# Token blocks of 128, 128, 256, 256 and 256 + 32 in place of 128, 256, 256, 256 and 128 + 32

**Profiler page.** One profiled execution on the slowest core, in us unless ns is written; L12 is line 12 of the kernel. 1 busy time (PEld: TensorE's weight loads), 2 busy tenths in 40 slices (PEclk: granted clock), 3 DMA queues, 4 the chain that ended last, 5 costly groups with the idle time before them and its releaser, 6 DMA issues. The chain is left out here.

```text
span 3858.6 us, 51050 instructions
## 1 busy us (share of the span) xinstructions
PE 2985.7 (77%) x17733; PEld 1921.7 (50%) x17733; DVE 2780.8 (72%) x5655; ACT 1439.9 (37%) x3929; POOL 1262.9 (33%) x1135
## 2 busy tenths in 40 slices
PE   6857668978888897859688897767687977866676
PEld 5846456655535564537346574544244644432221
DVE  2324887567889788668888796778687784786676
ACT  3212443234365354324453453233442352333232
POOL 0011222122334432323344433334335432434443
PEclk8878778988889998979789998888888789889888
DMA  5377756899989999999999999999899799999998
GB/s 160 125 276 289 280 214 253 317 380 359 408 343 385 386 413 417 409 360 414 361 366 399 416 417 394 418 374 392 334 342 410 312 374 399 410 419 421 413 421 332
DMA packets 262995, 1380.68 MB, mean 358 GB/s; under 512 B 33913, under 2 KB 70521, under 8 KB 126402
## 3 DMA queue, kind: packets, MB, share of 16 engines
q0 software_dynamic: 152064, 1107.36, 70.9%
q1 hardware_dynamic: 110674, 270.07, 18.8%
HBM read 1345.64 MB, written 32.70 MB: 357 GB/s over the span
## 5 line engine op out<-in xcount | busy, mean ns | idle before, releaser
L2077 POOL DMA_INDIRECT ring<-in_uv_dram,expert_id x1056 | 1222.3, 1157 | 2547.6 <-PE acc L2316 1306.0
L2203 DVE CUSTOM_DVE_ANT_0 ring<-ring,h_tile 128x1024 f32<-128x1024 f32 x1056 | 1277.7, 1226 | 368.4 <-DMA ring<-in_uv_dram,expert_id 333.2
L2316 PE MATMUL acc<-ring,diag 128*128 128x512 f32 (+1 forms) x2472 | 1312.0, 673 | 290.3 <-ACT diag L2281 217.4
L2316 PEld LDWEIGHTS acc<-ring,diag 128*128 128x128 f32 (+1 forms) x2472 | 490.0, 209 | 899.4 <-issue 498.2
L2102 DVE SCALAR_TENSOR_TENSOR y_dve<-ring,weights,y_dve 128x1024 f32<-128x1024 f32 x429 | 550.1, 1282 | 42.3 <-ACT weights L2269 25.3
L2263 ACT ACTIVATE acts<-dots 128x2 f32<-128x2 f32 x528 | 107.2, 203 | 983.1 <-DVE dots L2203 981.1
L816 PE MATMUL front<-hT,weights_in 128*128 128x257 f32 (+6 forms) x1600 | 309.5, 351 | 33.2 <-DVE hT L1582 25.6
L1163 PE MATMUL front<-h2T,weights_in 128*128 128x256 f32 (+2 forms) x1280 | 265.0, 365 | 64.6 <-DMA weights_in<-in_w_all_dram 63.2
L816 PEld LDWEIGHTS front<-hT,weights_in 128*128 128x128 f32 (+2 forms) x1600 | 266.8, 192 | 88.7 <-DVE hT L1582 28.8
L1163 PEld LDWEIGHTS front<-h2T,weights_in 128*128 128x128 f32 x1280 | 230.9, 209 | 116.2 <-issue 93.5
L2281 ACT ACTIVATE diag<-ident,weights 128x128 f32<-128x128 f32 x593 | 221.7, 391 | 108.7 <-PE acc L2316 81.9
(11 more groups left out here) (332 smaller groups left out, 3491.1 us busy)
## 6 DMA issues: line engine op xcount, KB each, us to landing
weights_in<-in_w_all_dram SPq DMA_DIRECT2D x340, 512.0 KB, 9.1
ring<-in_uv_dram,expert_id POOLq DMA_INDIRECT x1056, 13.0
s_unit<-score_rows SPq DMA_DIRECT2D x66, 128.0 KB, 10.4
score_rows<-score_out SPq DMA_DIRECT2D x64, 128.0 KB, 8.6
sub_keys<-in_sub_keys_dram SPq DMA_DIRECT2D x5, 1024.0 KB, 18.9
h_tile<-in_final_g_dram SPq DMA_DIRECT2D x9, 512.0 KB, 7.9
x_rows<-in_x_dram SPq DMA_DIRECT2D x8, 512.0 KB, 11.4
x_rows<-x_rows SPq DMA_DIRECT2D x8, 512.0 KB, 7.8
```

What stands on the lines that cost most here:

```text
L2077: e.indirect_dma_start(out=self.ring[:, kk % RING, :], out_offset=None, in_=self.i["uv"], in_offset=bass.IndirectOffsetOnAxis(ap=self.idx[ ...
L2203: n = e.tensor_tensor_reduce(part, part, self.hrow[:, m % 2, :], 1.0, 0.0, ALU.mult, ALU.add, self.dot[:, z, k:k + 1])
L2316: z = e.matmul(self.acc[0:n, d, :], self.diag[:, (at - 1) % 4, 0:n], self.ring[:, kk % RING, D + d * 512:D + (d + 1) * 512], start=first, ...
```

**Timings so far.**

- median of three runs: 3854.05 us (3846.96 to 3860.27)
- the profiled execution: 3860.35 us, span 3858.6 us
- busy: PE 77%, VectorE 72%, ScalarE 37%, GpSimd 33%
- bytes moved: 1380.68 MB, mean 358 GB/s
- of these the gathers (software queue): 1107.36 MB
- expert gathers: 1056, mean 13.0 us from issue to landing
- weight pieces: 340 of 512 KB

**Task.**

```python
h = rms_norm(x); proj = h @ w_in + b_in
att = sliding_window_attention(q, k, v, sinks)          # window 128, 8 query heads, 2 kv heads
rw, wkv_t, _ = rwkv7_time_mix(proj[..., OFF_B:OFF_GATE], wkv0, shift0, lp)   # a recurrence over tokens
x = x + (gate_a * (att @ w_up_a) + gate_b * (rw @ w_up_b)) @ w_o
h2 = rms_norm(x)
# peer_ffn, per token, for each of 8 heads:
s = (h2 @ w_query) against sub_keys                     # 2 x 128 scores
idx, gate = the best 16 of the 16 x 16 pairs            # out of 16384 experts
y += sum over 16 of gate * gelu(expert_u[idx] . h2) * expert_v[idx]
x = rms_norm(x + y)
```

**Change tried.** The blocks hold 1, 1, 2, 2 and 2 tiles, the last with the 32 decode tokens. `FETCHED`, the slots by which the blocks are to be ready, is given anew. A consequence in `owner` is that its `GROWING` pattern (7 of 8 accumulations on VectorE in the first slots) is no longer used, since block 1 is not larger than block 0. Buffers are laid out anew for a widest block of 288 tokens and for three row tiles in the last block, the candidate list of the pairs shares memory with the one-hot table, and VectorE waits for the first row buffer before it writes it a second time in the third row tile.

```diff
-BLOCK_TILES = (1, 2, 2, 2, 1)
+BLOCK_TILES = (1, 1, 2, 2, 2)
...
-NX = max(max(BLOCK_TILES) * P, LT + TS)
+NMAX = max(BLOCK_TILES) * P
+NX = max(NMAX, LT + TS)
+NPIECE = max(BLOCK_TILES[-1] + 1, max(BLOCK_TILES))
...
-FETCHED = (0, 48, 172, 298, 430)
+FETCHED = (0, 36, 110, 238, 366)
...
-        self.cand = sb("cand", P, TOPK * TOPK)
...
+        self.cand = self.hot[:, 0, :, :].rearrange("p a b -> p (a b)")
...
-            self.xr = s1("x_rows", P, 2, D)
+            self.xr = s1("x_rows", P, NPIECE, D)
...
-            self.sst = s1("score_out", P, 2, 2, 2, NKEY)
+            self.sst = s1("score_out", P, 2, NPIECE, 2, NKEY)
...
                 e.wait_ge(self.q_root, m + 1)
+                if tl >= 2:
+                    e.wait_ge(self.q_turned, 2 * (m - 1))
+                    e.wait_ge(self.rows_out[tl - 2], 32 * stored_rows(tl - 2, q))
```

More of the change, by code:

```diff
@@ L60 @@
 NSLOT = NU * SLOTS
+ATT_END = (2 * G * 2 + 2 * G + 2 * G) * WIN + 5 * 2 * G + 8
+ROPE_END = ATT_END + 2 * P + 7 * NX + 2 * TS + NSHIFT * (1 + NB) + 8
 def last(q):
@@ L412, in buffers @@
         self.sinks = sb("sinks", P, NQ)
-        self.within = sb("within", P, NX + TS)
+        self.within = sb("within", P, NMAX + TS)
         self.par = sb("pair_par", P, NP4, 5)
@@ L481, in buffers @@
                         self.cs = s2("rope_cs", P, 2, NX)
-                        s2("space_0", P, 672)
+                        s2("space_0", P, ATT_END - (KT + 1 + 2) * (1 + NX) - NSHIFT * NB - 2 * NX)
                         self.krow = s2("k_rows", P, 2, P)
@@ L514, in buffers @@
                     s1("el_" + n, P, NP4 * NX) for n in ("dec", "a", "kk", "t0", "t1", "cum"))
-                s1("space_1", P, 1256)
                 self.w2a2 = s1("w2a2", LW + LA, NP4, P)
                 self.g2 = s1("g2", LG, NP4, P)
+                s1("space_1", P, max(2, ROPE_END + G * NX - 6 * NP4 * NX - 2 * NP4 * P))
                 self.lmask = s1("level_masks", P, LEVELS + 1, P)
@@ L526, in buffers @@
             self.r1, self.nsa, self.apt = (big("ch_" + n) for n in ("r1", "nsa", "apt"))
-            big("space_2")
+            s1("space_2", P, 2 * NP4 * NX - 3 * NP4 * P)
             self.araw = big("ch_araw")
@@ L557, in buffers @@
             s1 = lambda n, *s, dt=F32: self.sb(a, n, list(s), dt)
-            self.xr = s1("x_rows", P, 2, D)
+            self.xr = s1("x_rows", P, NPIECE, D)
             self.h = s1("h_rows", P, 2, D)
             self.g2row = s1("g2_row", P, D)
-            s1("space_3", P, 520)
+            s1("space_3", P, (2 * NP4 + 2 + G) * NX + KT * (1 + NX) - (NPIECE + 3) * D)
             self.qcol = s1("col2", P, 3, 2)
@@ L1565, in front_dve @@
         ch.settle()
-        for lo, hi, every in ((0, NX, CH), (NX, NX + TS, NS)):
+        for lo, hi, every in ((0, NMAX, CH), (NMAX, NMAX + TS, NS)):
             ch(e.memset(self.within[:, lo:hi].rearrange("p (c w) -> p c w", w=every)[:, :, 0], 0.0))
@@ L1707, in front_dve @@
             e.wait_ge(self.el_act, 8 * q + 4)
-            starts = self.within[:, NX - prompt(q):NX - prompt(q) + N]
+            starts = self.within[:, NMAX - prompt(q):NMAX - prompt(q) + N]
             for l in range(NP4):
@@ L2138, in keys_second @@
             e.sem_inc(self.si_by, 1)
-            ch(e.tensor_tensor(self.cand[:].rearrange("p (a b) -> p a b", a=TOPK),
+            ch(e.tensor_tensor(self.cand.rearrange("p (a b) -> p a b", a=TOPK),
                                sv[:, 0, :].unsqueeze(2).to_broadcast([P, TOPK, TOPK]),
@@ L2146, in pairs @@
                 e.wait_ge(self.exp_by, u)
-            ch(e.max(out=self.bs[:, 0:8], in_=self.cand[:]))
+            ch(e.max(out=self.bs[:, 0:8], in_=self.cand))
             ch.settle()
-            ch(e.max_index(out=self.bp[:, 0:8], in_max=self.bs[:, 0:8], in_values=self.cand[:]))
-            ch(e.match_replace(out=self.cleft, in_to_replace=self.bs[:, 0:8], in_values=self.cand[:],
+            ch(e.max_index(out=self.bp[:, 0:8], in_max=self.bs[:, 0:8], in_values=self.cand))
+            ch(e.match_replace(out=self.cleft, in_to_replace=self.bs[:, 0:8], in_values=self.cand,
                                imm_value=-3.0e38))
```

**Forecast.** It took the kernel as DMA-bound once gathers flow, except at 330 to 880 us, where the interleaved front sets the rate. Start 330, blocks 370, 610, 808, 895 and tail 815 gave 3828, about 3830 us, between 3770 and 3905.

**After the run.** Change in run time: +2.4%.

The changed kernel took 3943.52 us (median of four runs, 3942.28 to 3943.84) against 3850.51 us of the kernel before (also four runs): a ratio of 1.024, 95% interval 1.0214 to 1.0265. It is slower by 93 us, where 3830 us had been forecast.

The account below looks back on a forecast made before the run.

Parts of the forecast that it names:

- The start: From 330 to 880 us: some 144 us of transfer time unused; block 1 to take 370 us with 83 gathers.
- Block 2: Third block's window: 148 gathers, about 201 MB, estimated at 610 us, between 515 at 390 GB/s and 698 at 288.
- stays bound by its front at 288 GB/s: Block 2, strongest way to the other side: 698 us in place of 610, kernel ending near 3918 us.
- Block 3: Fourth block's window: 256 gathers, 808 us, taken from 263 gathers in 830 us before.
- Block 4, the step that failed: Last block's window: 256 gathers instead of 269 in 910 us, about 41 us less, plus some 26: 895 us.
- plus some 26 us for 128 more tokens beside the decode work: Term in block 4's sum: the charge for its 128 added tokens, toward 895 us.
- The tail: Stretch after the last block: 298 gathers, 828 us at the old rate, 815 without the drain counted twice.
- longer undisturbed tail: End of the kernel: named as the rest of the gain, beside unused time shrinking from 144 to about 37 + 95 us.

**Why the prediction was wrong.**

**The main cause.** Forecast were 3830 us, 0.6% less than before, and 3905 at most; the kernel took 3943.52 us, 93 more than before. The change leaves more gathers to the tail, the stretch at the end in which the front is through and nothing runs beside them, and there a gather costs more time. The last block now holds tiles 6 and 7, so its front has to be through before the experts of tile 6 begin, at slot 384 in place of 448. That leaves 64 more slots, 124 more gathers by the windows of the profile, to the tail: it grew from 428 us for 154 gathers to 747 us for 278, which is 2.57 us for each one added. Beside block 2's front, of the same 256 tokens in both kernels, 82 fewer gathers saved 810 - 650 = 160 us, 1.95 us each. 124 gathers times the difference of 0.62 us are 77 us, and the two profiled executions differ by 83.5. What is left nearly cancels: at 1.95 us a gather, the 128 tokens that moved saved 122 us in block 1 and cost 95 in the last block, and block 3 became 31 us dearer. The tail is faster by the byte (405 GB/s, DMA share 0.99) and dearer by the gather: beside a front a gather also fills time that the front would take anyway.

What shows it: with the first three blocks as before and only the last two changed, from 256 and 128 + 32 tokens to 128 and 256 + 32, the kernel took 3936.08 us, nearly the same as with the whole change. Up to 1690 us it runs as the kernel before; behind that both have 416 front tokens and 685 or 686 gathers, and it needs 76 us more. Its tail has 130 gathers more, at 2.58 us each, and at 1.95 us a gather the 128 tokens that it moved saved 73 us in block 3 and cost 68 in the last block. With the gathers cut to an eighth of their bytes, the changed kernel stayed 73 us behind the old one (3472.35 against 3399.35, one run each): a gather cost 1.41 us beside block 2's front and 2.05 in the tail, and the moved tokens saved 161 us in block 1 and cost 154 in the last block. In these two pairs the front's work was moved at a nearly even price; the gathers lost their cover.

Three things limit this. With full gathers the tail is at a DMA share of 0.99, with thin ones at 0.26 with VectorE busy 547.5 of 590 us: the two tails have different limits, and that 73 us come so near to 93 is in part chance. The price beside a front is not fixed: a better share of slots between the two last blocks won 34 us with a tail as long. And that the price difference is the cause is worked out from windows; no run changed the tail's length by itself.

**The start.** The prediction said that the transfer time left unused from 330 to 880 us was all that could be won, and that block 1 would come to 370 us with 83 gathers. It came to 360 with 72, at 336 GB/s in place of 288. This step was right. Measured by the prediction's own 390 GB/s, blocks 1 and 2 left 50 and 83 us unused, where 37 and 95 had been forecast.

**Block 2.** Forecast 610 us with 148 gathers, measured 650 with 166. At 1.95 us a gather, a price that comes from this block itself, the 18 more gathers are 35 of the 40 us. The prediction had feared that this block stays bound by its front at 288 GB/s, and the kernel ends near 3918 us. It is bound by its front, for with an eighth of the gathered bytes it still took 610 us, but it moves 340 GB/s.

**Block 3.** Forecast 808 us with 256 gathers, measured 840 with 252, at 387 GB/s in place of 396. With thin gathers it took 720 us in the changed kernel and 730 in the one before, so its engines' own work did not grow. The cause of these 32 us is open.

**Block 4, the step that failed.** The forecast took 41 us off this block for 13 fewer gathers and added "plus some 26 us for 128 more tokens beside the decode work": 895 us. No working is given for the 26, and no run shows them. The block took 1015 us with 274 gathers, five more than before; with these taken off at 1.95 us each, the tokens cost 95 us (with thin gathers 154). Of the 120 us that were missing, 69 are the price of the tokens, 35 the 18 gathers more than forecast, and 16 the price of the 13 gathers, put at 3.2 us each. The forecast had a better price at hand: it had taken 180 us off block 1 for 128 tokens and 24 gathers, and 200 us off block 2 for 100 gathers, which leaves 132 us for the tokens. Charged here in place of the 26, they would have brought the sum to 3934 us. That this is so near the measured time is partly luck, as 122 and 95 us were measured; but it would have turned the forecast round.

**The tail.** Its own price was right: 815 us for 298 gathers are 2.73 us each, and 747 for 278 are 2.69. The two last stretches together were forecast at 1710 us for 554 gathers and came to 1762 for 552. What the prediction passed over is that the "longer undisturbed tail", named there beside a thin gain, is the dear place for a gather. A stretch at full DMA share is still a loss when the work that could have covered it has been pressed into stretches where DMA has room. Against the fullest slice's 421 GB/s, blocks 2 and 4 left 125 and 195 us unused, where they had left 60 and 102. The Trainium skill has a rule that bears on this, "Perfetto Trace Analysis", section "Optimization Strategy": where the most-contended engine changes with time, interleaving the regimes may help. The change did the opposite, and the trace agrees, with 747 us of nearly pure gathering in place of 428.

**The schedule.** A better share of slots between the two last blocks took the changed kernel to 3909.98 us. So at least 34 of the 93 us are the fetch schedule's; whether a still better one would win back more of the other 60 was not tried. Moving 62 accumulations from TensorE to VectorE beside the last block won 13 us. Which of the front's waits holds that block stays open.

**What to carry to other kernels.**

Where two programs are interleaved, price each unit of work twice from the trace: beside the other program and alone. Take the price from the difference of two stretches, not from an average. A full DMA share at the end, as in this case, can mean that nothing is left to overlap, and not that all is well; ask at which slot the covering work has to be through, and how much of the other program that leaves alone. Work moved between two stretches should be charged in the second at the price that it was credited with in the first.

**What the runs showed of the hardware.**

With 62 accumulations moved away from TensorE, the granted clock of the last block fell from 0.87 to 0.82 on the mean, so TensorE stood longer at the lower of its two levels (1.2 and 2.4 GHz), in a block in which it was busy 760 of 1000 us and not 856 of 1020. Over the whole kernel the granted clock was 0.872 to 0.875 in the four runs, and 0.880 to 0.887 without the move. Part of what less work should have given may have gone there; no run separates it.

The core held 421 GB/s over whole slices in the tail. In "Perfetto Trace Analysis", section "Roofline", the Trainium skill gives about 435 GB/s as the bound of the 16 DMA engines together when only one core is active, and the trace agrees with a ceiling near that.
